# Causal attention: a second buffer for one head's exponentials, and one instruction in place of three for the negated maximum

## The edit

The exponentials of head 1 go to PP[:, 1] in even blocks and to a new buffer PODD in odd ones, and wait for the transposes of two blocks before (`chunks(u - 1)`) rather than of the block before (`chunks(u)`); head 0 is as it was. The instruction that adds the bias and takes the maximum now multiplies by the negated scale and takes the minimum, so that its result is the bias of the exponential as it stands; the memset ahead of it, the wait behind it and the instruction that scaled and negated the maximum are gone, and the exponential has scale -1.

```diff
+    PODD = at("PODD", 120, [P, SEQ])
...
+        def probs(self, u, s):
+            return PODD[:] if s == 1 and u % 2 else PP[:, s]
...
                 last = nc.tensor.transpose(PA[:, s * HALF + (kb - 4 * c) * P:s * HALF + (kb - 4 * c + 1) * P],
-                                           PP[:, s, kb * P:(kb + 1) * P], IDENT[:])
+                                           self.probs(u, s)[:, kb * P:(kb + 1) * P], IDENT[:])
...
                     act.wait_ge(NEG_MAX, 2 * u + s + 1)
-                    if self.chunks(u):
-                        act.wait_ge(TURNED[s], self.chunks(u))
+                    before = self.chunks(u - s) if u >= s else 0
+                    if before:
+                        act.wait_ge(TURNED[s], before)
                     k = 8 + 2 * (u % 2) + s
-                    nc.scalar.activation(PP[:, s, 0:(qb + 1) * P], PS[s][:, w], ACT.Exp, bias=SM[:, k:k + 1], scale=self.scale,
+                    nc.scalar.activation(self.probs(u, s)[:, 0:(qb + 1) * P], PS[s][:, w], ACT.Exp, bias=SM[:, k:k + 1], scale=-1.0,
...
-                        k = 2 * (u % 2) + s
-                        st(tv.memset(SM[:, 31:32], 0.0))
-                        st.link(tv.tensor_tensor_reduce(PS[s][:, w], PS[s][:, w], self.bias(p, s)[:, SEQ - (qb + 1) * P:], 1.0, NEG,
-                                                        ALU.add, ALU.max, SM[:, k:k + 1]))
-                        tv.tensor_scalar(SM[:, 8 + k:9 + k], SM[:, k:k + 1], -self.scale, None, ALU.mult).then_inc(NEG_MAX, 1)
+                        k = 8 + 2 * (u % 2) + s
+                        tv.tensor_tensor_reduce(PS[s][:, w], PS[s][:, w], self.bias(p, s)[:, SEQ - (qb + 1) * P:], -self.scale, -NEG,
+                                                ALU.add, ALU.min, SM[:, k:k + 1]).then_inc(NEG_MAX, 1)
```

## The program it belongs to

```python
# MLA: heads of 64 + 32 columns, scale = 96 ** -0.5, plain causal mask
s = (einsum('bqhd,bkhd->bhqk', q_nope[:, q0:kend], k_nope[:, :kend])
     + einsum('bqhr,bkr->bhqk', q_rope[:, q0:kend], k_rope[:, :kend])) * scale
s = where(mask, s, -inf)
p = softmax(s, axis=-1)
out = einsum('bhqk,bkhd->bqhd', p, v[:, :kend])

# dilated attention: heads of 64 columns, scale = 64 ** -0.5, a bias per head from
# the distance; three dilated windows, merged by their softmax denominators
s = einsum(q, k) * scale + bias
m = max(s); p = exp(s - m); denom = sum(p)
o = einsum(p, v) / denom
```

## Where the time went without the edit

| | |
|---|---|
| median of 3 runs | 3582.37 us (3577.61 to 3586.03) |
| the profiled execution's own time | 3581.02 us |
| its span in the profile | 3579.1 us |
| busy in the span: TensorE, VectorE, ScalarE | 91%, 59%, 36% |
| granted clock of TensorE, mean | 0.954 |
| MLA attention, 268 to 485 us: TensorE, VectorE, ScalarE busy; granted clock | 180.16, 117.95, 97.54 us of 217; 0.97 |
| dilated attention, 2438 to 2612 us: the same | 139.77, 101.78, 75.26 us of 174; 0.90 |

### Its profile

One profiled execution on the slowest core, in us unless ns is written; L12 is line 12 of the kernel. 1 busy time (PEld: TensorE's weight loads), 2 busy tenths in 40 slices (PEclk: granted clock), 3 DMA queues, 4 the chain that ended last, 5 costly groups with the idle time before them and its releaser, 6 DMA issues.

```text
span 3579.1 us, 38614 instructions
## 1 busy us (share of the span) xinstructions
PE 3260.5 (91%) x15234; PEld 2556.9 (71%) x15234; DVE 2096.5 (59%) x3007; ACT 1276.4 (36%) x1872; POOL 394.8 (11%) x427
## 2 busy tenths in 40 slices
PE   6998889999899999889999999897868989999997
PEld 5764556777778787567888887685556768888876
DVE  5555554645454554667777755685554677777334
ACT  1464423342342424463323223313414443333123
POOL 0000000030210203020000003240010310000001
PEclk7999999999999999989999999998978999999999
DMA  5120101111412111132222443422054332224332
GB/s 136 51 45 5 51 12 31 49 62 45 65 33 73 49 59 59 36 121 91 83 93 84 139 134 107 132 62 80 1 76 135 109 118 90 75 81 154 102 110 93
DMA packets 344883, 280.32 MB, mean 78 GB/s; under 512 B 52128, under 2 KB 313728, under 8 KB 344416
## 3 DMA queue, kind: packets, MB, share of 16 engines
q1 hardware_dynamic: 322480, 196.30, 19.3%
q0 software_dynamic: 22224, 81.56, 7.0%
HBM read 221.46 MB, written 52.82 MB: 77 GB/s over the span
## 4 chain that ended last, share of the span: by engine, by line
PE 68%; DVE 13%; issue 8%; ACT 5%; DMA 3%; SPq 2%; POOL 1%; ACTq 0%; DVEq 0%; POOLq 0%
PE PS L355 39%; PE PS L2125 12%; PE PA L2125 7%; PE PB L1545 1%; DVE WL L324 1%; SPq L455 1%; PE PA L806 1%; PE PB L818 1%; DMA DEC<-ssd_decay_sums 1%; DVE ACC L1785 1%; PE PA L395 1%; DVE XL L1808 1%; PE PS L795 1%; DMA WS<-in_ffn_w_out_dram 1%; DVE ACC L1789 1%
## 5 line engine op out<-in xcount | busy, mean ns | idle before, releaser
L355 PE MATMUL PS<-XH,WH 128*128 128x512 f32 x1776 | 624.4, 411 | 64.1 <-DVE WL L324 38.5
L355 PE MATMUL PS<-XL,WH 128*128 128x512 f32 x1776 | 596.0, 395 | 0.0
L355 PE MATMUL PS<-XH,WL 128*128 128x512 f32 x1776 | 593.7, 394 | 0.0
L317 ACT ACTIVATE WH<-WS 128x1024 fp32r<-128x1024 f32 (+1 forms) x235 | 231.7, 990 | 910.0 <-PE PS L355 855.9
L355 PEld LDWEIGHTS PS<-XH,WH 128*128 128x128 f32 x1776 | 338.0, 192 | 167.7 <-issue 36.6
L355 PEld LDWEIGHTS PS<-XL,WH 128*128 128x128 f32 x1776 | 340.5, 192 | 72.7 <-issue 2.2
L355 PEld LDWEIGHTS PS<-XH,WL 128*128 128x128 f32 x1776 | 338.8, 191 | 72.8
L324 DVE TENSOR_TENSOR WL<-WS,WH 128x1024 fp32r<-128x1024 f32 (+1 forms) x235 | 272.7, 1161 | 192.3 <-ACT WH L317 192.0
L355 PE MATMUL PS<-TQH,WH 128*128 128x512 f32 x448 | 162.2, 397 | 9.2 <-DVE WL L324 8.6
L355 PE MATMUL PS<-TQL,WH 128*128 128x512 f32 x448 | 160.4, 393 | 0.0
L355 PE MATMUL PS<-TQH,WL 128*128 128x512 f32 x448 | 160.4, 393 | 0.0
(11 more groups left out here) (621 smaller groups left out, 6169.1 us busy)
## 6 DMA issues: line engine op xcount, KB each, us to landing
RAW<-in_ffn_w_in_dram SPq DMA_DIRECT2D x36, 1024.0 KB, 5.2
WS<-in_ffn_w_out_dram SPq DMA_DIRECT2D x48, 512.0 KB, 4.1
WS<-in_ssd_w_in_dram SPq DMA_DIRECT2D x40, 512.0 KB, 3.8
DEC<-ssd_decay_sums SPq DMA_DIRECT2D x32, 512.0 KB, 3.7
WS<-in_ffn_w_in_dram SPq DMA_DIRECT2D x32, 512.0 KB, 3.9
TQF<-ffn_hidden POOLq DMA_DIRECT2D x14, 1024.0 KB, 8.0
x_residual<-ACC POOLq DMA_DIRECT2D x6, 2048.0 KB, 7.8
WS<-in_w_mix_in_dram SPq DMA_DIRECT2D x22, 512.0 KB, 3.9
```

What stands on the lines that cost most here:

```text
L317: nc.scalar.activation(WH[:, s, 0:cols], WS[:, s, 0:cols], ACT.Copy).then_inc(W_HI[s], 1)
L355: last = nc.tensor.matmul(PS[s][0:width, c], w[:, s, k * width:(k + 1) * width], x[:, k, c], start=(k == 0 and j == 0), stop=(k == kt - 1 ...
```

## Expected

The prediction took a closed ring of waits, not one engine's rate, to bound the larger attention blocks. Savings of 13 us (dilated), 8 us (MLA) and 4 us (maximum), 25 us together, gave 3557 us, range 3545 to 3570.

## On the chip

Change in run time: -1.1%.

The changed kernel takes 3543.55 us (median of 4 runs, 3536.66 to 3550.36) against 3581.57 us before: 38 us less, a ratio of 0.9892 with a 95% interval of 0.9873 to 0.9911. The profiled execution took 3539.95 us.

What follows compares the result with a forecast made beforehand.

Steps and rivals of the forecast that it cites:

- closed ring: Attention blocks with five or more key tiles: scores await the second head's previous exponentials, these TensorE's transposes, these VectorE's copy.
- 13 + 8 + 4 = 25 us: Whole kernel: buffer saves 13 us in the dilated layer and 8 us in MLA, shorter maximum 4 us, giving 3557 us.
- The second exponential follows the first at once: Dilated block shown: the second buffer removes ScalarE's 0.74 us wait for transposes, since the second maximum is ready by then.
- MLA 8 us, the dilated layer 13 us, for the buffer: Buffer's saving: 13 of 15.4 us ScalarE waits in the dilated layer, 8 of 13.1 us in MLA.
- The shorter maximum, 4 us: VectorE in attention: at least 0.15 us saved 128 times, 19 us of work, a fifth of it on the path.
- The scaled minimum might run longer: Strongest way to a slower kernel: 0.3 us more in each of 128 minima, 38 us, 3595 us; slower by over 0.2%: 0.03.
- The rival: Follow-up theory, both attention layers: the shorter maximum lies on the path far more often than counted, explaining the 13 us excess.
- the theory of the clock: Follow-up theory, both attention layers: TensorE's clock falls after idle time; with the maximum alone about 8 us off, 3574 us.

## Afterwards

### Why the prediction was wrong: 25 us of schedule, and a clock that was not in the sum

The forecast was 3557 us, with a range from 3545 to 3570; the kernel takes 3543.55 us. It said that the attention runs in a closed ring: the scores of a block wait for the exponentials of the block before, and those for TensorE to finish its transposes. The second buffer was to take 21 us of such waits away and the shorter maximum 4 us. The direction and the ring held; the saving was 38 us and not 25.

**The step that failed is the sum**, "13 + 8 + 4 = 25 us": it has no term for TensorE's clock. It counted idle time and instructions, and took every other duration as it stood. But TensorE's work in the attention ran partly at its lower clock. In the first trace of each kernel the granted clock was 0.95 in MLA and 0.90 in the dilated layer before, and 0.97 and 0.95 after; in the second 0.95 and 0.93, and 0.96 and 0.94. Of the two levels, 2.4 and 1.2 GHz, the lower one came after idle time. Some of the ring's waits thus cost twice: once as idle time, and again when the next scores or transposes ran at half speed. To separate the two, the shortest time of each shape of block over all traces of one schedule was taken as its length without falls of the clock, and the steps from block to block, 31 in each layer, were summed (an estimate, from two to four traces; "each trace" lists those in which the layer had no filler):

| us | before | after | difference of the means |
|---|---|---|---|
| MLA, blocks without falls | 205.6 | 194.7 | -10.9 |
| dilated, blocks without falls | 152.7 | 138.7 | -14.0 |
| falls in MLA, each trace | 6.9, 6.9, 14.9 | 1.8, 5.0 | -6.2 |
| falls in the dilated layer, each trace | 11.4, 5.8, 11.1 | 2.5, 3.4 | -6.5 |

**The main cause of the 38 us: 25 us are the shorter ring, and some 13 us are falls of the clock that no longer happen.** The clock's part was missing from the forecast. It is the less certain one, as traces of one kernel differ by up to 8 us in it. A second count needs no shortest blocks: from the first to the last instruction of both layers TensorE's idle time fell by 23 us and its busy time, for the same work, by 11 us (means of two traces each). A third points the same way. Over 23 timed runs of the kernel before the mean granted clock was 0.955, over 9 of the changed one 0.959; (1 - 0.955) x 3585 - (1 - 0.959) x 3543 is about 16 us, with an uncertainty of some 6 us. That counts the lower clock also where nothing waited for TensorE: over 49 timed runs of the kernel before 0.01 of clock went with some 16 us of time and not with 36, so it is an upper bound. The clock gave some 10 to 15 us; the size is left open within that.

That the schedule's part is the forecast's 25 us almost to the figure is partly luck: the buffer gave less than was counted and the maximum more.

The clock's part is shown and not only argued, in one place. TensorE idled 2.33 us ahead of a projection in MLA, and then eight matmuls of the scores took 5.29 us, in each of the three places and in both traces of the kernel before. With 14 useless transposes in the gap and nothing else changed they took 3.60 us in all three. The kernel as a whole was 0.26% (0.09 to 0.43) faster, though not beyond the scatter of ten further runs of the kernel before. With idle time filled in the dilated layer the kernel was 0.17% (0.03 to 0.30) faster with 90 transposes more. The Trainium skill describes this in "TensorE: Matmul & The Clock Gate", section "HAM oscillation — how this bites in real kernels": repeated waits, there for transfers, send the engine to its lower clock, so that the work behind each wait starts slow. The trace agrees that the work behind a wait runs slow, here a wait for ScalarE: a weight load takes 0.34 us behind the gap, 0.19 us otherwise. That the falls which went with the change went because of its shorter waits is inferred from the same place: the new buffer cuts that gap from 2.33 to 1.91 us, and over all traces 12 of 12 blocks had a fall behind the longer gap and 3 of 9 behind the shorter.

Point by point:

- **The second exponential follows the first at once.** Right. Its 0.74 us of waiting for the transposes is gone, and in the dilated layer the blocks with qb = 6 take 5.93 us instead of 6.79, those with qb = 7 6.59 instead of 7.49. With the buffer alone the kernel saved 26.5 us.
- **MLA 8 us, the dilated layer 13 us, for the buffer.** Somewhat too much. The schedule of both parts together gave 10.9 and 14.0 us; less some 6 to 8 us for the maximum, 17 to 19 us are left for the buffer where 21 were counted. The ring also takes in the blocks with qb = 0, whose scores wait for both exponentials of the block before as well; there the buffer saves 1.5 us, which the block with qb = 1 gives back.
- **The shorter maximum, 4 us.** Too small. Each maximum frees 0.21 to 0.25 us of VectorE and not the 0.15 us of the removed scaling alone: the scaling had also waited for the read of the maximum's accumulator, 0.18 us from the start of the one to the start of the other, where now the copy starts with the read. On top of the buffer it does nothing in the blocks with qb = 6 and 7 of the dilated layer (5.93 and 6.59 us with and without it), since the first exponential waits there for ScalarE's own copy. It shortens those with qb = 1, 3 and 4 by 0.3 to 0.5 us, about 6 us in all by the blocks and some 8 with the others; the runs say 12 us with the clock's part in it. A rule of the Trainium skill ("VectorE: DVE Perf Modes", section "Rules for kernel authors") says that in a chain on VectorE it is the number of operations that counts. The trace agrees: with the memset and the scaling gone the second maximum starts 1.02 us after the first and not 1.27 us.
- **The scaled minimum might run longer.** It did not: 1.10 and 1.13 us against 1.09 for 896 columns.
- **The parts overlap, which the sum did not ask.** With the maximum alone the kernel saved 25.5 us, with the buffer alone 26.5, with both 38. The copy that gates the last transposes stands behind both maxima, so a shorter maximum shortens the same wait that the buffer removes: 0.45 us in a block with qb = 6, which took 6.34 us with the maximum alone. Falls of the clock, too, can be taken away only once. How the 25.5 us divide between schedule and clock is not shown.

The rival was that all of the excess is the shorter maximum on the path. It fails as a full account, because filled idle time alone removed falls and shortened blocks, and because the changed kernel's blocks lost fewer us to falls. It is right for the maximum alone, which saved 25.5 us, three times the 8 us that the theory of the clock had given it.

### What to carry to other kernels

Look up the granted clock of a stage before you sum its waits. Where it is clearly under 1 and TensorE waits often and briefly, a removed wait can give back more than its own length: here 38 us, where the waits and instructions alone gave 25. Compare blocks of one shape in one trace: where the order is static, look up the granted clock in those that take longer than the shortest. Take more than one trace of each kernel, as the falls vary from run to run. And two changes that shorten one ring don't add up; measure each alone.

### What the runs showed of the hardware that was not expected

- A fall cost a block mostly 1.2 to 1.7 us, and 2 to 3 us where it lasted longer. In MLA it came after 2.33 us of idle time in TensorE at the same three places in each of four traces, after 1.91 us in 3 of 9 blocks, and not once when idle time there was cut to 0.80 us.
- Where it doesn't follow one long gap it is not repeatable: the same code of the dilated layer lost 11.4 and 5.8 us to it, and MLA with no change 6.9, 6.9 and 14.9 us. Much of the kernel's own scatter (3564 to 3596 us in one session) may come from there: over 49 timed runs of the kernel before, time and mean granted clock have a correlation of -0.70.
